# Up slabs beside the scatter: both parts of x in one matmul of 512 columns

## The chip, the cores and the metric

The kernel runs on one core of one Trainium2 chip. The metric is the device time of one execution in microseconds (us), the median of repeated runs on the same chip. Names used below: PE is TensorE (PEld its weight loads), DVE is VectorE, ACT is ScalarE, POOL is GpSimd, SP is SyncE, whose queue issues nearly all DMA transfers. PSUM banks hold 512 float32 columns on 128 partitions.

## The reference, cut to what matters

The program is a network of two blocks on 256 tokens of width 1024, batch 1. The change touches the PEER layer of the first block, a layer of 128 x 128 = 16384 single-neuron experts:

```python
q = (t @ w_q).reshape(T, PEER_HEADS, 2, PEER_HALF)
s = einsum('thsd,hskd->thsk', q, sub_keys)           # 8 heads, 2 sides, 128 keys
...                                                  # top 16 per side, top 16 of the 256 pairs
experts, gates                                       # (T, 128) numbers of experts and their gates
u = expert_u[eb]
act = gelu(einsum('td,tkd->tk', xb, u)) * gb
out = einsum('tk,tkd->td', act, expert_v[eb])
```

The kernel does not gather. It computes gelu(x U) for all 16384 experts and all tokens, multiplies it with a matrix G that holds the gates of the chosen experts and zero elsewhere, and multiplies the product with all of V. The outputs and weights are float32.

## The kernel before, in words

All weights stream through a ring of four slabs of 128 x 1024 float32 (`raw`). Each slab is split in two parts with the precision that a fast matmul takes: ACT copies it into `whi` (`split_hi`, L237, signal `hi_ready`), DVE subtracts to give `wlo` (`split_lo`, L245, signal `lo_ready`). The activations x are split likewise into `xhi` and `xlo`, the two halves of one buffer `x2`. A product x w is then the sum of three: whi xhi, whi xlo and wlo xhi.

An "up" slab turns the 1024 features into 128 outputs for 256 tokens. `up` (L273 to L275) does it in 24 matmuls of 256 columns, three for each of eight feature tiles, all added up in the first half of one of two banks. `up_halves` (L294, L298), which the feed-forward layers use, does it in 16: for each feature tile `whi` against a view of 512 columns that holds `xhi` and `xlo` side by side ("long", `xhi` into the first half of the bank, `xlo` into the second), then for each tile `wlo` against `xhi`, 256 columns into the second half ("short"). Whoever reads the bank must add its halves. `up_halves` needs `hi_ready` for its first half and `lo_ready` for its second; `up` needs `lo_ready` at once. Both raise `slabs_done` with their last matmul, and the bank is given back by `up_evac`.

The PEER layer has 128 up slabs. During the first 63 (E1 = 63) DVE and POOL choose the experts. During the next 64 (`SCAT`), the stage of this change, G is built for four tokens per slab ("the scatter"): for each token DVE writes a one-hot column times the gate into one of two buffers HOT1 (`one_token`, L1755, signal `hot_a`), for four tokens at once one-hot columns into HOT2 (`four_tokens`, L1761, `hot_b`), and PE multiplies the two (L1522, `pair`, two tokens at a time, `hot_free`) into banks 2 and 3, from which ACT copies into `arena` (`g_out`, L1587, `g_evac`). The last up slab stands alone. Then 128 "down" slabs multiply with V (L338 to L340), for which DVE forms the product with G (`prod`, L1793), ACT its high part (L1606) and DVE its low part (L1800).

The order of work in one step of the scatter is written out by hand for each engine, and each engine works through its list in order:

- PE: 12 matmuls of the up slab, tokens 0 and 1 (`pair` half 0), 12 matmuls, tokens 2 and 3 (`pair` half 1).
- ACT: `split_hi` of a later slab, `g_out`, `gelu` (L1559) of the slab just done, from the bank into `HR` (its profile name is h), with the signal `up_evac`.
- DVE: `one_token` 0 and 1, `split_lo` of the slab three ahead, `one_token` 2 and 3, `four_tokens` of the next step. `one_token` waits on `hot_free` for the matmul of two tokens earlier.
- SP: `load` of the slab seven ahead (it waits for that ring slot's `lo_ready`), then the store of the gelu's result into `act_spill` (L1861, waits on `up_evac`). The results of the last four keys stay in `HR`.

Three small transfers are issued by POOL after the down slabs (L2338 to L2340), each with a semaphore of its own. They are waited for by PE ahead of a transpose (L1983), by DVE ahead of the masks of the next layer, and by DVE at the very end.

Of the kernel before, what the change touches and what calls it, by code (L numbers as in the profile page):

```python
# [18 lines left out]
ACT = mybir.ActivationFunctionType  # L19
ALU = mybir.AluOpType  # L20
# [111 lines left out]
def build(nc, t):  # L132
    ctx = ExitStack()
    with ctx:
# [72 lines left out]
        def at(n0, i, r, U):  # L207
            return n0 + r + i * U
# [71 lines left out]
                    between()  # L280
            last.then_inc(slabs_done, 1)

        def up_halves(pe, n0, u0, i, r, U, uU=None, x_ready=None):


            n, u = at(n0, i, r, U), at(u0, i, r, U if uU is None else uU)
            q, b = slot(n0, r), (u0 + r) % 2
            pe.wait_ge(hi_ready, n + 1)
            pe.wait_ge(up_evac, u + 1)

            def long(k):
                w = slice(q * 1024 + k * P, q * 1024 + (k + 1) * P)
                both = x2[:, :].rearrange("p (s c) -> p s c", s=2)[:, :, k * SEQ:(k + 1) * SEQ]
                return nc.tensor.matmul(bank[b][:, :], whi[:, w], both, start=k == 0, stop=k == KT - 1)  # L294

            def short(k, stop):
                w = slice(q * 1024 + k * P, q * 1024 + (k + 1) * P)
                return nc.tensor.matmul(bank[b][:, SEQ:2 * SEQ], wlo[:, w], xhi[:, k * SEQ:(k + 1) * SEQ],  # L298
                                        start=False, stop=stop, skip_group_check=True)

            if x_ready is not None:
                pe.wait_ge(lo_ready, n + 1)
                for k in range(KT):
                    pe.wait_ge(nlo_done, x_ready + k + 1)
                    if k == KT - 1:
                        short(k, False)
                    last = long(k)
                    if k < KT - 1:
                        short(k, False)
            else:  # L310
                for k in range(KT):
                    long(k)
                pe.wait_ge(lo_ready, n + 1)
                for k in range(KT):
                    last = short(k, k == KT - 1)
            last.then_inc(slabs_done, 1)
# [1160 lines left out]
        def spill_sem(q):  # L1477
            return s(f"act_moved{q}")
# [4 lines left out]
        def pe_peer(pe):  # L1483
            turn_pe(pe, T_WQ)
            up(pe, N_WQ, U_WQ, 0, 0, 4, SEQ, x_ready=lo_base(T_WQ))
            steps(pe, 15, 4, lambda i, r: up(pe, N_WQ + 1, U_WQ + 1, i, r, 4, SEQ))

            pe.wait_ge(s("keys_in"), 16)
            for tt in range(TT):
                for hs in range(2 * PH):  # L1490
                    if tt == 0 and hs % 4 == 0:
                        pe.wait_ge(up_evac, U_WQ + hs + 4 + 2)
                    last = nc.tensor.matmul(bank[score_bank(4 * tt + hs // 4)][:, (hs % 4) * P:(hs % 4 + 1) * P],
                                            QT[:, hs * SEQ + tt * P:hs * SEQ + (tt + 1) * P],
                                            KEY[:, hs * KEYS:(hs + 1) * KEYS], start=True, stop=True)
                    if hs % 4 == 3:
                        last.then_inc(s("scores"), 1)
            pe.wait_ge(s("scores_in"), 6)
            steps(pe, COLS_AT, 4, lambda i, r: up(pe, N_U, U_U, i, r, 4, SEQ))

            pe.wait_ge(s("gates"), 1)
            for tt in range(TT):
                for x, src in enumerate((II[:, (2 * tt) * NHK:(2 * tt + 1) * NHK],
                                         II[:, (2 * tt + 1) * NHK:(2 * tt + 2) * NHK],
                                         GATE[:, tt * NHK:(tt + 1) * NHK])):
                    last = nc.tensor.transpose(bank[4 + x // 2][:, (x % 2) * SEQ + tt * P:(x % 2) * SEQ + (tt + 1) * P],
                                               src, ident[:, :])
            last.then_inc(s("cols_tr"), 1)
            for k in range(COLS_AT, E1):
                up(pe, N_U + k, U_U + k, 0, 0, 4, SEQ)  # L1510

            def pair(i, r, half):

                for x in range(TPS // 2):
                    y = half * (TPS // 2) + x
                    tokens = i * (4 * TPS) + r * TPS + y + 1
                    pe.wait_ge(s("hot_a"), tokens)
                    if y == 0:
                        pe.wait_ge(s("hot_b"), i * 4 + r + 1)
                        pe.wait_ge(s("g_evac"), i * 4 + r + 1)  # L1520
                    o = bank[2 + r % 2][:, y * P:(y + 1) * P]
                    nc.tensor.matmul(o, HOT1[:, y % 2 * P:(y % 2 + 1) * P],  # L1522
                                     HOT2[r % 2][:, y * P:(y + 1) * P].bitcast(F32),
                                     start=True, stop=True).then_inc(s("hot_free"), 1)

            def step(i, r):
                up(pe, N_U + E1, U_U + E1, i, r, 4, SEQ, between=lambda: pair(i, r, 0))
                pair(i, r, 1)

            pe.sem_inc(s("hot_free"), TPS)  # L1530
            steps(pe, SCAT, 4, step)
            up(pe, N_U + KEYS - 1, U_U + KEYS - 1, 0, 0, 4, SEQ)
            down_pe(pe, N_V, D_V, KEYS)

        def act_peer(act, chain):
# [45 lines left out]
            def g_out(i, r):  # L1581
# [5 lines left out]
                nc.scalar.activation(dst, bank[2 + r % 2][:, 0:TPS * KEYS].rearrange("p (t k) -> p t k", k=KEYS),  # L1587
                                     ACT.Copy).then_inc(s("g_evac"), 1)

            split_hi(act, N_U + E1 + AHEAD, 0, 0, 4)  # L1590
            gelu(N_U + E1, U_U + E1, 0, 0)

            def step2(i, r):
                split_hi(act, N_U + E1 + 1 + AHEAD, i, r, 4)
                g_out(i, r)
                gelu(N_U + E1 + 1, U_U + E1 + 1, i, r)

            steps(act, SCAT - 1, 4, step2)
            g_out(0, SCAT - 1)

            def y_step(n0, d0, i, r):
# [17 lines left out]
        def dve_peer(dve, chain):  # L1619
# [138 lines left out]
            def four_tokens(k0, i, r):  # L1758
# [4 lines left out]
                                        c4.unsqueeze(2).to_broadcast([P, TPS, P]),  # L1763
                                        ALU.is_equal).then_inc(s("hot_b"), 1)

            def step(i, r):
                one_token(i, r, 0)
                one_token(i, r, 1)
                split_lo(dve, N_U + E1 + AHEAD, i, r, 4)
                one_token(i, r, 2)  # L1770
                one_token(i, r, 3)
                four_tokens(1, i, r)
# [4 lines left out]
            for y in range(TPS):  # L1777
                one_token(last // 4, last % 4, y)
                if y == 1:
                    split_lo(dve, N_U + KEYS - 2 + AHEAD, 0, 0, 4)  # L1780

            def prod(k0, i, r):

                k = at(k0, i, r, 4)
                q, b = (k0 + r) % 4, (D_V + k0 + r) % 2
                if isinstance(k, int) and k < KEPT:
                    dve.wait_ge(up_evac, U_U + KEYS - KEPT + k + 1 + 2)
                else:
                    dve.wait_ge(spill_sem(q), rounds(k0, i, r, 4) * 16 + 16 + 16 * (KEYS // 4 - 1))
                dve.wait_ge(y_lo, at(D_V + k0, i, r, 4) - 1)  # L1790
# [48 lines left out]
        def sp_peer_loads(sp):  # L1839
# [14 lines left out]
            def act_dram(i, r, k0=0):  # L1854
                k = at(k0, i, r, 4)
                return t["act_spill"][k] if isinstance(k, int) else \
                    t["act_spill"][bass.ds(k, 1)].rearrange("a p c -> (a p) c")

            def put(i, r):
                sp.wait_ge(up_evac, at(U_U, i, r, 4) + 1 + 2)  # L1860
                sp.dma_start(act_dram(i, r), HR[:, r * SEQ:(r + 1) * SEQ]).then_inc(spill_sem(r), 16)  # L1861

            def store(i, r):
                load(sp, N_U + lead, i, r, 4)
                put(i, r)

            steps(sp, KEYS - 2 * KEPT, 4, store)
            for r in range(KEPT):
                store(KEYS // 4 - 2, r)
            for k in range(KEYS - KEPT, KEYS):  # L1870
                load(sp, N_U + lead + k, 0, 0, 4)

# [73 lines left out]
        def pe_hgrn(pe):  # L1946
# [32 lines left out]
                    nc.tensor.matmul(bank[4 + hc // 4][:, (hc % 4) * P:(hc % 4 + 1) * P], a, b,  # L1979
                                     start=True, stop=True).then_inc(s("level_mm"), 1)  # L1980

            pe.wait_ge(s("onr_in"), 16)
            nc.tensor.transpose(bank[7][:, 0:P], ONR, ident[:, :]).then_inc(s("onr_tr"), 1)  # L1983
            pe.wait_ge(up_evac, U_HG + 16 + 2)
            wide(0)
# [171 lines left out]
        def dve_hgrn(dve, chain):  # L2157
# [109 lines left out]
            dve.wait_ge(up_evac, U_HG + 16 + 2)  # L2267
            dve.wait_ge(s("q_silu"), 1)
            dve.wait_ge(s("scores_zero"), 1)
            dve.wait_ge(s("masks"), 16)  # L2270
            split(0)
            q_side(0)
            split(1)
# [61 lines left out]
        def pool_hgrn(pool):  # L2335
            split_lo_pool(pool, N_V + KEYS - 2 + AHEAD)
            pool.wait_ge(y_new, KEYS)
            pool.dma_start(GROW, t["final_norm"]).then_inc(s("last_row"), 16)  # L2338
            pool.dma_start(MASK, t["tables"][:, TAB_LEVEL:TAB_LEVEL + len(LEVELS) * P]).then_inc(s("masks"), 16)
            pool.dma_start(ONR, t["hg_out_norm"]).then_inc(s("onr_in"), 16)  # L2340
            nc.gpsimd.memset(PP, 0.0).then_inc(s("scores_zero"), 1)

        FFN = ((N_FF0, U_FF0, D_FF0, T_FF0), (N_FF1, U_FF1, D_FF1, T_FF1))
# [400 lines left out]


        def dve_output(dve):
            dve.wait_ge(s("last_row"), 16)
            turn_dve_out(dve, GROW)

        def pe_block2(pe):  # L2750
# [196 lines left out]
```

## Time and profile before

| | us |
|---|---|
| median of 3 runs | 1697.04 (1697.02 to 1697.94) |
| the profiled execution | 1697.7 |
| its span (first to last instruction) | 1695.9 |
| busy in the span: PE | 1664.8 |
| busy: DVE | 1286.7 |
| busy: ACT | 1031.6 |
| busy: POOL | 114.5 |

The profile is of one execution. A view of groups gives, for each line, the busy time, the mean of one instruction, and the idle time of its engine just ahead with what ended it. A timeline gives start and length of each instruction; matmuls are pipelined, so that one starts well before the one ahead has ended, and the distance between starts is what an instruction costs. A mean granted clock of 1.00 is the higher level of TensorE's clock. The scatter lies between 476 and 718 us of the span.

### The profile page before, as it was taken

The numbers are of one execution on the slowest core, as the hardware profiler recorded it, in microseconds if no ns is written. First come the engines' busy times: TensorE is split into PE (matmuls) and PEld (weight loads), VectorE is DVE, ScalarE is ACT, GpSimd is POOL, SyncE is SP. The second block draws the span as 40 slices with busy tenths as digits, with TensorE's granted clock in tenths as the row PEclk, the third lists the DMA queues.
The fourth block names the chain that finished last, engine by engine and source line by source line (L and its number), as shares of the span: only waits on it lengthen the run. The fifth ranks groups of instructions, "written<-read, shape, count | busy, mean of one in ns | idle before, by whom it ended". The sixth has DMA issues, their size and how long they took to land.

```text
span 1695.9 us, 34377 instructions
## 1 busy us (share of the span) xinstructions
PE 1664.8 (98%) x10835; PEld 1505.4 (89%) x10835; DVE 1286.7 (76%) x2365; ACT 1031.6 (61%) x1628; POOL 114.5 (7%) x102
## 2 busy tenths in 40 slices
PE   8999999999999999999999999999999999999998
PEld 7998889999999999988888888898888888878886
DVE  6866773899977777777777777789777777977776
ACT  7766655776556666654545455665576657766665
POOL 0024300344100000000000000100000000000000
PEclk9999999999999999999999999999999999999999
DMA  5543355777765555477787777542445564246563
GB/s 204 179 150 97 117 204 179 201 225 224 242 202 175 170 174 178 164 232 243 239 277 240 244 241 240 184 152 78 158 162 188 194 189 153 100 152 196 190 193 112
DMA packets 113405, 315.62 MB, mean 186 GB/s; under 512 B 12640, under 2 KB 44768, under 8 KB 112960
## 3 DMA queue, kind: packets, MB, share of 16 engines
q1 hardware_dynamic: 112032, 310.43, 56.5%
q0 software_dynamic: 848, 4.00, 0.7%
q8 instruction: 36, 0.59, 0.1%
q10 hardware_dynamic: 464, 0.40, 0.1%
q14 instruction: 25, 0.20, 0.0%
HBM read 296.43 MB, written 18.35 MB: 186 GB/s over the span
## 4 chain that ended last, share of the span: by engine, by line
PE 94%; DVE 2%; ACT 2%; issue 1%; DMA 1%; ACTq 0%; DVEq 0%; POOL 0%; POOLq 0%
PE bank L273 12%; PE bank L274 12%; PE bank L275 12%; PE bank L338 11%; PE bank L339 11%; PE bank L340 11%; PE bank L294 9%; PE bank L298 5%; PE bank L1522 3%; PE bank L1979 2%; PE bank L330 1%; PE bank L332 1%; PE bank L331 1%; DMA iota<-in_iota 1%; DVE h L510 0%
## 5 line engine op out<-in xcount | busy, mean ns | idle before, releaser
L245 DVE TENSOR_TENSOR wlo<-raw,whi 128x1024 fp32r<-128x1024 f32 x499 | 612.4, 1230 | 132.1 <-ACT whi L237 119.6
L237 ACT ACTIVATE whi<-raw 128x1024 fp32r<-128x1024 f32 x524 | 550.1, 1052 | 19.9 <-PE bank L332 14.0
L273 PE MATMUL bank<-x,whi 128*128 128x256 f32 (+1 forms) x1728 | 506.1, 293 | 1.5 <-DVE x L713 0.7
L275 PE MATMUL bank<-x,wlo 128*128 128x256 f32 (+1 forms) x1728 | 491.1, 284 | 0.0
L274 PE MATMUL bank<-x,whi 128*128 128x256 f32 (+1 forms) x1728 | 490.5, 284 | 0.0
L273 PEld LDWEIGHTS bank<-x,whi 128*128 128x128 f32 x1728 | 330.6, 191 | 5.2 <-issue 3.6
L274 PEld LDWEIGHTS bank<-x,whi 128*128 128x128 f32 x1728 | 331.3, 192 | 0.1
L275 PEld LDWEIGHTS bank<-x,wlo 128*128 128x128 f32 x1728 | 330.3, 191 | 0.0
L338 PE MATMUL bank<-whi,yhi 128*128 128x512 f32 x816 | 319.4, 391 | 0.8 <-DVE ylo L2319 0.7
L339 PE MATMUL bank<-wlo,yhi 128*128 128x512 f32 x816 | 318.2, 390 | 0.0
L340 PE MATMUL bank<-whi,ylo 128*128 128x512 f32 x816 | 317.6, 389 | 0.0
L338 PEld LDWEIGHTS bank<-whi,yhi 128*128 128x128 f32 x816 | 153.4, 188 | 33.5 <-issue 1.2
L340 PEld LDWEIGHTS bank<-whi,ylo 128*128 128x128 f32 x816 | 153.2, 188 | 32.4
L339 PEld LDWEIGHTS bank<-wlo,yhi 128*128 128x128 f32 x816 | 153.4, 188 | 29.4
L294 PE MATMUL bank<-x,whi 128*128 128x512 f32 x704 | 177.4, 392 | 0.9 <-DVE x L713 0.7
L1606 ACT ACTIVATE yhi<-h 128x256 fp32r<-128x256 f32 x128 | 53.4, 417 | 170.5 <-PE bank L340 167.1
L294 PEld LDWEIGHTS bank<-x,whi 128*128 128x128 f32 x704 | 129.2, 188 | 27.1 <-issue 1.2
L1559 ACT ACTIVATE h<-bank 128x256 f32<-128x256 f32 x128 | 49.0, 383 | 150.0 <-PE bank L275 149.7
L1800 DVE TENSOR_TENSOR ylo<-h,yhi 128x256 fp32r<-128x256 f32 x128 | 54.4, 425 | 66.5 <-ACT yhi L1606 66.3
L298 PEld LDWEIGHTS bank<-x,wlo 128*128 128x128 f32 x704 | 96.9, 190 | 6.9
L298 PE MATMUL bank<-x,wlo 128*128 128x256 f32 x704 | 100.2, 282 | 0.0
L1755 DVE TENSOR_SCALAR h<-iota,h 128x128 f32<-128x128 f32 x256 | 76.9, 343 | 22.9 <-PE bank L1522 22.9
(321 smaller groups left out, 1718.1 us busy)
## 6 DMA issues: line engine op xcount, KB each, us to landing
raw<-in_stream SPq DMA_DIRECT2D x524, 512.0 KB, 3.6
act_spill<-h SPq DMA_DIRECT2D x124, 128.0 KB, 3.3
h<-act_spill SPq DMA_DIRECT2D x124, 128.0 KB, 3.9
h<-in_x SPq DMA_DIRECT2D x2, 512.0 KB, 4.6
arena<-in_keys POOLq DMA_DIRECT2D x1, 1024.0 KB, 6.2
h_spill<-h SPq DMA_DIRECT2D x1, 1024.0 KB, 7.6
arena<-h_spill POOLq DMA_DIRECT2D x1, 1024.0 KB, 6.9
arena<-in_g_final POOLq DMA_DIRECT2D x1, 512.0 KB, 8.8
```

The source lines that it names most:

```text
L237: nc.scalar.activation(whi[:, q * 1024:(q + 1) * 1024], raw[:, q * 1024:(q + 1) * 1024], ACT.Copy).then_inc(hi_ready, 1)
L245: nc.vector.tensor_tensor(wlo[:, q * 1024:(q + 1) * 1024], raw[:, q * 1024:(q + 1) * 1024], whi[:, q * 1024:(q + 1) * 1024].bitcast(F32), ...
L273: nc.tensor.matmul(bank[b][:, 0:T], whi[:, w], xhi[:, x], start=k == 0, stop=False)
L274: nc.tensor.matmul(bank[b][:, 0:T], whi[:, w], xlo[:, x], start=False, stop=False)
L275: last = nc.tensor.matmul(bank[b][:, 0:T], wlo[:, w], xhi[:, x], start=False, stop=k == KT - 1)
L294: return nc.tensor.matmul(bank[b][:, :], whi[:, w], both, start=k == 0, stop=k == KT - 1)
L298: return nc.tensor.matmul(bank[b][:, SEQ:2 * SEQ], wlo[:, w], xhi[:, k * SEQ:(k + 1) * SEQ], start=False, stop=stop, skip_group_check=True)
L338: nc.tensor.matmul(o, yhi[:, y], whi[:, w], start=first, stop=False, skip_group_check=True)
L339: nc.tensor.matmul(o, yhi[:, y], wlo[:, w], start=False, stop=False, skip_group_check=True)
L340: return nc.tensor.matmul(o, ylo[:, y], whi[:, w], start=False, stop=True, skip_group_check=True)
L1755: nc.vector.tensor_scalar(HOT1[:, y % 2 * P:(y % 2 + 1) * P], iota[:, :], c1(I1T), c1(GT_COLS), ALU.is_equal, ALU.mult).then_inc(s("hot_a" ...
L1800: nc.vector.tensor_tensor(ylo[:, yq * SEQ:(yq + 1) * SEQ], PRD[:, yq * SEQ:(yq + 1) * SEQ], yhi[:, yq * SEQ:(yq + 1) * SEQ].bitcast(F32), ...
```

## The change

The 64 up slabs of the scatter go from `up` to `up_halves`. The first pair of tokens stands between the long and the short matmuls, the second behind the slab. The bank is now emptied in three operations: ACT copies the second half into `HR` (`half_out`), DVE adds the first half (`half_sum`, which gives the bank back through `up_evac`), and ACT applies Gelu in `HR` (`half_gelu`, signal `u_act`), one step later in its list. SP's store of these keys waits on `u_act`, and so does `prod` for three of the four keys that stay in `HR`. The three transfers of POOL share one semaphore `hg_in`, and its waiters wait for all three.

```diff
         def up_halves(...)
             else:
                 for k in range(KT):
                     long(k)
+                if between:
+                    between()
                 pe.wait_ge(lo_ready, n + 1)
                 for k in range(KT):
                     last = short(k, k == KT - 1)
...
             def step(i, r):                      # PE
-                up(pe, N_U + E1, U_U + E1, i, r, 4, SEQ, between=lambda: pair(i, r, 0))
+                up_halves(pe, N_U + E1, U_U + E1, i, r, 4, between=lambda: pair(i, r, 0))
                 pair(i, r, 1)
...
+            def half_out(k0, i, r):              # ACT
+                q = (k0 + r) % 4
+                act.wait_ge(slabs_done, at(N_U + k0, i, r, 4) + 1 + RING)
+                act.wait_ge(spill_sem(q), rounds(k0, i, r, 4) * 16 + 16)
+                nc.scalar.activation(HR[:, q * SEQ:(q + 1) * SEQ], bank[(U_U + k0 + r) % 2][:, SEQ:2 * SEQ], ACT.Copy)\
+                    .then_inc(s("u_half"), 1)
+            def half_gelu(k0, i, r):
+                q = slice((k0 + r) % 4 * SEQ, ((k0 + r) % 4 + 1) * SEQ)
+                act.wait_ge(up_evac, at(U_U + k0, i, r, 4) + 1 + 2)
+                nc.scalar.activation(HR[:, q], HR[:, q], ACT.Gelu).then_inc(s("u_act"), 1)
             split_hi(act, N_U + E1 + AHEAD, 0, 0, 4)
-            gelu(N_U + E1, U_U + E1, 0, 0)
+            half_out(E1, 0, 0)
             def step2(i, r):
                 split_hi(act, N_U + E1 + 1 + AHEAD, i, r, 4)
                 g_out(i, r)
-                gelu(N_U + E1 + 1, U_U + E1 + 1, i, r)
+                half_gelu(E1, i, r)
+                half_out(E1 + 1, i, r)
             steps(act, SCAT - 1, 4, step2)
+            half_gelu(E1 + SCAT - 1, 0, 0)
             g_out(0, SCAT - 1)
...
+            def half_sum(k0, i, r):              # DVE
+                q = slice((k0 + r) % 4 * SEQ, ((k0 + r) % 4 + 1) * SEQ)
+                dve.wait_ge(s("u_half"), at(k0 - E1, i, r, 4) + 1)
+                nc.vector.tensor_tensor(HR[:, q], HR[:, q], bank[(U_U + k0 + r) % 2][:, 0:SEQ], ALU.add)\
+                    .then_inc(up_evac, 1)
             def step(i, r):
                 one_token(i, r, 0)
                 one_token(i, r, 1)
                 split_lo(dve, N_U + E1 + AHEAD, i, r, 4)
+                half_sum(E1, i, r)
                 one_token(i, r, 2)
                 one_token(i, r, 3)
                 four_tokens(1, i, r)
...                                              # after the last step's four tokens
+            half_sum(E1 + last, 0, 0)
...
             def store(k0, i, r):                 # SP
                 load(sp, N_U + lead + k0, i, r, 4)
+                if k0 < E1:
+                    sp.wait_ge(up_evac, at(U_U + k0, i, r, 4) + 1 + 2)
+                else:
+                    sp.wait_ge(s("u_act"), at(k0 - E1, i, r, 4) + 1)
...
-            pe.wait_ge(s("onr_in"), 16)
+            pe.wait_ge(s("hg_in"), 48)
...                                              # likewise "masks" and "last_row" on DVE
-            pool.dma_start(GROW, t["final_norm"]).then_inc(s("last_row"), 16)
+            pool.dma_start(GROW, t["final_norm"]).then_inc(s("hg_in"), 16)
...                                              # likewise MASK and ONR
```

## Rows read from the trace of the kernel before

**Rows 1.** The page, parts 1 and 4: busy time, chain by engine
```profile
PE 1664.8 (98%) x10835; PEld 1505.4 (89%) x10835; DVE 1286.7 (76%) x2365; ACT 1031.6 (61%) x1628; POOL 114.5 (7%) x102
PE 94%; DVE 2%; ACT 2%; issue 1%; DMA 1%; ACTq 0%; DVEq 0%; POOL 0%; POOLq 0%
```
**Rows 2.** Busy time by stage: PE, PEld, DVE, ACT, POOL, clock, DMA share, GB/s
```profile
476.00:720.00 244.00, 244.00 (x2078) 244.00 (x2078) 189.94 (x386) 151.28 (x195) 0.00 (x0) 1.00 0.53 175
```
**Rows 3.** Waits of DVE, 476 to 720 us: total, times, longest
```profile
DVE h L1755 <- PE bank L1522: 22.9, 62, 0.4
```
**Rows 4.** Timeline of one scatter step on PE: start, length
```profile
560.15 0.36 PE L273 MATMUL bank<-x,whi 128*128 128x256 f32 x1
560.35 0.28 PE L274 MATMUL bank<-x,whi 128*128 128x256 f32 x1
560.47 0.28 PE L275 MATMUL bank<-x,wlo 128*128 128x256 f32 x1
...
563.42 0.28 PE L275 MATMUL bank<-x,wlo 128*128 128x256 f32 x1
563.54 0.61 PE L1522 MATMUL bank<-ylo,h 128*128 128x128 f32 x4
563.91 0.36 PE L273 MATMUL bank<-x,whi 128*128 128x256 f32 x1
```
**Rows 5.** Timeline of the same step on ACT and DVE
```profile
563.74 0.38 ACT L1559 ACTIVATE h<-bank 128x256 f32<-128x256 f32 x1 [1.33 <-PE bank L275]
...
561.44 1.22 DVE L245 TENSOR_TENSOR wlo<-raw,whi 128x1024 fp32r<-128x1024 f32 x1 [0.48 <-ACT whi L237]
562.59 0.60 DVE L1755 TENSOR_SCALAR h<-iota,h 128x128 f32<-128x128 f32 x2
```
**Rows 6.** Groups by line, 476 to 720 us: busy, mean ns, idle before
```profile
L1755 DVE TENSOR_SCALAR h<-iota,h 128x128 f32<-128x128 f32 x256 | 76.9, 343 | 22.9 <-PE bank L1522 22.9
```
**Rows 7.** Timeline of a feed-forward layer, where up_halves runs
```profile
1305.35 1.98 PE L294 MATMUL bank<-x,whi 128*128 128x512 f32 x8
1307.16 1.11 PE L298 MATMUL bank<-x,wlo 128*128 128x256 f32 x8
1308.11 2.00 PE L294 MATMUL bank<-x,whi 128*128 128x512 f32 x8
1308.40 0.38 ACT L2396 ACTIVATE arena<-bank 128x256 f32<-128x256 f32 x1 [1.79 <-PE bank L298]
1308.81 0.42 DVE L2439 TENSOR_TENSOR arena<-arena,bank 128x256 f32<-128x256 f32 x1 [0.94 <-ACT arena L2396]
```
**Rows 8.** Timeline of the end of the scatter and the first down slab
```profile
717.70 0.61 PE L1522 MATMUL bank<-yhi,h 128*128 128x128 f32 x4
718.35 1.09 ACT L1587 ACTIVATE arena<-bank 128x512 f32<-128x512 f32 x1
720.44 0.42 DVE L1800 TENSOR_TENSOR ylo<-h,yhi 128x256 fp32r<-128x256 f32 x1 [0.54 <-ACT yhi L1606]
720.78 0.42 DVE L1793 TENSOR_TENSOR h<-h,arena 128x256 f32<-128x256 f32 x1
721.02 0.46 PE L338 MATMUL bank<-whi,yhi 128*128 128x512 f32 x1
```
**Rows 9.** POOL's last small transfer with time to landing, and its reader
```profile
arena<-in_hg_out_norm POOLq DMA_DIRECT2D x1, 64.0 KB, 5.2
L1983 PE MATMUL bank<-ident,arena x1: 272/272/272, 1122.7 to 1122.7; 128*128 128x128 f32 x1
```
**Rows 10.** Busy time by stretch, and matmuls at the lower clock (columns as rows 2)
```profile
125.00:129.00 4.00, 4.00 (x22) 4.00 (x23) 0.00 (x0) 1.39 (x2) 2.76 (x1) 0.57 0.00 0
1684.00:1690.00 6.00, 4.08 (x18) 3.03 (x17) 4.25 (x8) 4.74 (x12) 0.00 (x0) 1.00 0.00 0
125.76 0.41 PE L275 MATMUL bank<-x,wlo 128*128 128x256 f32 x1
125.97 0.41 PE L273 MATMUL bank<-x,whi 128*128 128x256 f32 x1
```

More of the change, by code:

```diff
@@ L281, in up, with up_halves @@
             last.then_inc(slabs_done, 1)
-        def up_halves(pe, n0, u0, i, r, U, uU=None, x_ready=None):
+        def up_halves(pe, n0, u0, i, r, U, uU=None, x_ready=None, between=None):
             n, u = at(n0, i, r, U), at(u0, i, r, U if uU is None else uU)
@@ L1786, in prod @@
                 if isinstance(k, int) and k < KEPT:
-                    dve.wait_ge(up_evac, U_U + KEYS - KEPT + k + 1 + 2)
+                    dve.wait_ge(s("u_act"), SCAT - KEPT + 1 + k + 1) if k < KEPT - 1 else \
+                        dve.wait_ge(up_evac, U_U + KEYS + 2)
                 else:
@@ L1857, in act_dram, with store @@
                     t["act_spill"][bass.ds(k, 1)].rearrange("a p c -> (a p) c")
[L1859 to L1869, printed above, removed]
+            def store(k0, i, r):
+                load(sp, N_U + lead + k0, i, r, 4)
+                if k0 < E1:
+                    sp.wait_ge(up_evac, at(U_U + k0, i, r, 4) + 1 + 2)
+                else:
+                    sp.wait_ge(s("u_act"), at(k0 - E1, i, r, 4) + 1)
+                q = (k0 + r) % 4
+                sp.dma_start(act_dram(i, r, k0), HR[:, q * SEQ:(q + 1) * SEQ]).then_inc(spill_sem(q), 16)
+            steps(sp, E1 - 3, 4, lambda i, r: store(0, i, r))
+            for k in (E1 - 3, E1 - 2, E1 - 1, E1):
+                store(k, 0, 0)
+            steps(sp, KEYS - 2 * KEPT - E1 - 1, 4, lambda i, r: store(E1 + 1, i, r))
+            for k in range(KEYS - 2 * KEPT, KEYS - KEPT):
+                store(k, 0, 0)
             for k in range(KEYS - KEPT, KEYS):
@@ L2269, in dve_hgrn @@
             dve.wait_ge(s("scores_zero"), 1)
-            dve.wait_ge(s("masks"), 16)
+            dve.wait_ge(s("hg_in"), 48)
             split(0)
@@ L2337, in pool_hgrn @@
             pool.wait_ge(y_new, KEYS)
-            pool.dma_start(GROW, t["final_norm"]).then_inc(s("last_row"), 16)
-            pool.dma_start(MASK, t["tables"][:, TAB_LEVEL:TAB_LEVEL + len(LEVELS) * P]).then_inc(s("masks"), 16)
-            pool.dma_start(ONR, t["hg_out_norm"]).then_inc(s("onr_in"), 16)
+            pool.dma_start(GROW, t["final_norm"]).then_inc(s("hg_in"), 16)
+            pool.dma_start(MASK, t["tables"][:, TAB_LEVEL:TAB_LEVEL + len(LEVELS) * P]).then_inc(s("hg_in"), 16)
+            pool.dma_start(ONR, t["hg_out_norm"]).then_inc(s("hg_in"), 16)
             nc.gpsimd.memset(PP, 0.0).then_inc(s("scores_zero"), 1)
@@ L2746, in dve_output @@
         def dve_output(dve):
-            dve.wait_ge(s("last_row"), 16)
+            dve.wait_ge(s("hg_in"), 48)
             turn_dve_out(dve, GROW)
```

## The prediction

> **What bounds the kernel now.** I read the page first: TensorE is busy for 98% of the span and holds 94% of the chain that ended last [rows 1], so what is saved or lost on PE in any stage shows one for one in the time. Then the busy time of the scatter, 476 to 720 us: PE and its weight loads are busy without a gap at the higher clock (1.00, the 2.4 GHz level), while DVE is busy for 189.94 us and ACT for 151.28 us of the 244 [rows 2]. Per slab (64 of them) that is 2.97 us of DVE and 2.36 us of ACT beside 3.76 us of PE. No wait of PE stands in this stretch; the other engines wait for PE. DVE's tokens wait 22.9 us in 62 waits for a pair's matmul [rows 3], and the gelu waits 1.33 us of a step for the slab's last matmul [rows 5]. PE alone sets the end here, and the question is whether that stays so.
>
> **What PE gains.** In the step shown, matmuls of 256 columns start 0.12 us apart (560.35 to 560.47), the first behind a pair costs 0.08 more (560.15 to 560.35), a pair is 0.37 (563.54 to 563.91), and the step is 3.76 (560.15 to 563.91) [rows 4]. In the feed-forward layers, where the same two loops run, eight long matmuls take 1.81 us (1305.35 to 1307.16) and eight short ones 0.95 (1307.16 to 1308.11) [rows 7]. The new step on PE alone: 1.81 + 0.08, pair 0.37, 0.95 + 0.08, pair 0.37, together 3.66 us. That is 0.10 less than 3.76, and 64 x 0.10 = 6 us less in all.
>
> **What PE loses: a circle of waits.** The second pair needs tokens 2 and 3 from DVE. Before, DVE makes them behind split_lo, at 562.59, and they are ready (by 563.19) 0.35 us ahead of the pair at 563.54 [rows 4, 5]. In the changed list half_sum of the same slab stands between split_lo and token 2. half_sum waits for half_out, and half_out waits for `slabs_done` of this very slab, the signal of its last short matmul. DVE works in order, so tokens 2 and 3 can't be begun until the slab has ended, ACT has copied and DVE has added. PE meanwhile stands before the second pair, and the next slab stands behind that pair. No buffer covers it: HOT1 has two buffers and a spare bank is there, but the order on DVE puts the whole chain behind the slab's end. The length of the chain, counted from the start L of the last short matmul:
>
> - to the start of half_out: 0.32 us, as the gelu today (563.42 to 563.74) [rows 4, 5]; a feed-forward copy starts 0.41 behind its last short matmul (1308.11 less 0.12, to 1308.40) [rows 7]. I take 0.34.
> - half_out, a copy of 256 columns out of a bank, to the start of half_sum: 0.41 us (1308.40 to 1308.81) [rows 7].
> - half_sum itself is 0.42 us [rows 7]; the next independent operation starts 0.34 behind its start, as one product behind another of the same shape (720.44 to 720.78) [rows 8].
> - token 2: 0.343 us [rows 6]; token 3 ends 0.26 us later (two take 0.60) [rows 5].
> - from DVE's end to PE: 0.16 us at 720.86 to 721.02 [rows 8]. I take 0.12 as the middle between this and the immediate start that a waiting queue could show.
>
> Token 2 is thus ready at L + 0.34 + 0.41 + 0.34 + 0.34 = L + 1.43, token 3 at L + 1.69. The matmul of token 3 starts at L + 1.81, its two passes take half of a pair, 0.19, and the next slab begins at L + 2.00. Unhindered it begins at L + 0.12 + 0.37 = L + 0.49. The stall is 1.51 us a step. From a slab's first matmul to L it is 1.89 + 0.37 + 0.91 = 3.17 us (the short ones to the start of the last: 0.83, and 0.08). The period becomes 3.17 + 2.00 = 5.17 us instead of 3.76: 1.41 more.
>
> The lower bound of the stall: the shortest of every link (0.32, 0.41, 0.34, 0.343, 0.26, then nothing to PE, passes 0.19) gives 1.86 - 0.49 = 1.37. The upper: 0.41 + 0.41 + 0.42 (no overlap between the two DVE operations) + 0.343 + 0.26 + 0.16 + 0.19 + 0.08 (first matmul after a gap) = 2.27, less 0.49 = 1.78.
>
> **How often.** The loop runs 63 times with half_sum ahead of token 2. The 64th step makes all its tokens first, so it only has the gain. 63 x 1.41 = 88.8, less 0.1.
>
> **The end of the stage.** Today g_out of the last step starts 0.77 us behind the start of the last matmul of its slab (the pair starts at 717.70, so that matmul at 717.58; g_out at 718.35), and 2.67 us later the first down slab starts without a gap on PE (721.02) [rows 8]. In the new list half_gelu stands ahead of that last g_out: L + 0.34 + 0.41 + 0.42 + 0.03 for the hand-over and 0.33 for a Gelu in `HR` make L + 1.53 instead of L + 0.77, and the chain to the first down slab is as long as before. That is 0.75 us more, once; between 0 and 1.
>
> **What the rest of the change costs.** In the new circle DVE has 2.97 + 0.42 = 3.39 us of work a step and ACT 2.36 + 0.42 = 2.78 (three operations of about 0.4 where there was one of 0.38 are a copy and a Gelu on ACT and a sum on DVE), both under 5.17, and even under the 3.66 of the unhindered PE. ACT's g_out waits for the pair, at about L + 2.3, ends at L + 3.4, and half_gelu at L + 3.8; half_out of the next slab is wanted at L + 5.5. If that slack of 1.7 us were gone, ACT would be the next to be late. SP stores a key when half_gelu is done instead of when the gelu is, some 3 us later, and its next load stands behind this store; but the load fetches a slab for four steps on, 20 us, and DMA was busy for 0.53 of the stage [rows 2]. The Gelu on ACT follows copies as it did before; I count no load of a table (0, and none is in the stage today). Starting a slab on `hi_ready` instead of `lo_ready` can gain nothing where PE never waits for the slab. The shared semaphore `hg_in` makes the first reader wait for three transfers; the last takes 5.2 us to land, issued by 1070, and its reader on PE runs at 1122.7 [rows 9]. Some 48 us cover it: 0.
>
> **The sum.** The profiled execution took 1697.7 us with a span of 1695.9, so 1.8 lie around it. 1695.9 + 88.8 - 0.1 + 0.75 = 1785.4 of span and 1787.2 with what lies around it. The median of the runs is 0.7 below the profiled execution, so I forecast 1786.5 us. By the bounds of the stall, less the 0.10 gained: 63 x 1.27 = 80 and 63 x 1.68 = 106, so 1777 to 1804.
>
> **Rival 1, the other side: faster.** PE isn't held, because tokens 2 and 3 reach it in time, and the time is 1697.0 - 6 = 1691. The mechanism is DVE's place in the list: the point from which it decides is that half_sum starts 0.95 us or more ahead of the second pair (0.34 to token 2 and 0.60 for both tokens). For it speak only the free times of DVE (0.79 us a step) and ACT. Against it: half_sum would then start ahead of the last short matmul that it must wait for, two hand-overs later. It could be true only if I had misread whose slab is waited for, this step's or the one before.
>
> **Rival 2, the clock.** PE would stand still for 1.5 of every 5.2 us, sixty-three times, where today it has no gap. If the granted clock falls, matmuls of 256 columns start 0.21 us apart instead of 0.12, as in the stretch from 125 to 129 us, where the clock's mean is 0.57, mostly the 1.2 GHz level [rows 10]. The 3.66 us of a step grow by 0.21/0.12, at most 2.7 us. In all steps that is 1786 + 63 x 2.7 = 1956, in half of them 1871. For it: a stall in every step of a long stage is new to this trace. Against it: near the end, where PE is busy for 4.08 of 6 us, the granted clock is 1.00 throughout [rows 10], a busy share of 68% against the 71% here. The Trainium skill, "TensorE: Matmul & The Clock Gate" (A second HAM failure mode: psum-queue depth-cycling), warns that small idle times between groups of matmuls, repeated in every iteration, can make the clock swing between its two levels; by that rule the time is this rival's and not my forecast's. The row at 1684 us speaks against it, though it is a single gap.
>
> **How the numbers follow.** The stall as worked out: 0.90. Rival 1: 0.04. Rival 2: 0.05. Something that costs or saves less than 0.2%, for instance a stall about as long as the gain: 0.01. What a measurement of this kernel can tell from no change is about 0.2%, 3.4 us. The time is that of the likeliest case, 1786.5. The range takes the bounds 1777 to 1804 and some more for links that no row shows in this combination (a wait with a register's value inside a loop on DVE, 0.1 us a step either way, 6 us): 1769 to 1808. Slower 0.95, same 0.01, faster 0.04.
>
> **What would show it.** In the changed profile, a wait of PE's L1522 for DVE's token (line of `one_token`) or its weight load, some 63 times, 1.2 to 1.7 us each and about 90 us in total; DVE idle ahead of half_sum, released by ACT's half_out; a scatter of about 330 us instead of 241; long matmuls 0.226 us apart and short ones 0.12; the clock at 1.00. The down stage and all behind it should be as before but for the shift. I am wrong if PE shows no gap ahead of the second pair (rival 1), if the starts of short matmuls lie 0.21 us apart (rival 2), or if the first down slab starts late by more than a microsecond.

## The result: 95 us slower, by a stall ahead of the second pair of each step

The changed kernel takes 1792.32 us (1792.11 to 1793.05, 4 runs) against 1697.18 us before, a ratio of 1.056 (95% interval 1.0545 to 1.0576). The forecast was 1786.5 us, range 1769 to 1808. The profiled execution has a span of 1790.5 us.

The page of the changed kernel, parts 1 and 4, answers to [rows 1]:

```profile
PE 1681.0 (94%) x10323; PEld 1483.8 (83%) x10323; DVE 1299.8 (73%) x2429; ACT 1053.4 (59%) x1692; POOL 114.5 (6%) x102
PE 90%; DVE 4%; ACT 3%; issue 2%; DMA 1%; DVEq 1%; ACTq 0%; POOL 0%; POOLq 0%
```

PE is busy for 94% instead of 98% and has 90% of the last chain instead of 94%; DVE and ACT have 4% and 3% of it instead of 2% each. The scatter and the down stage behind it by windows, columns as in [rows 2]:

```profile
476.00:815.00 339.00, 261.64 (x1564) 224.24 (x1564) 204.94 (x450) 172.65 (x257) 0.00 (x0) 1.00 0.39 126
815.00:1160.00 345.00, 344.44 (x1521) 284.93 (x1520) 251.73 (x383) 174.91 (x257) 1.10 (x2) 1.00 0.74 243
```

All of the loss is in the scatter: 339 us where it was 244, and PE is busy for 261.64 us of them. The first down slab starts at 816.12 us instead of 721.02, which is 95.1 us later. The granted clock is 1.00. DMA is busy for 0.39 of the stretch instead of 0.53, and no wait of PE, DVE or ACT in it is for a transfer. The waits (total, times, longest):

```profile
DVE h L1789 <- ACT h L1598: 131.7, 64, 2.4
ACT h L1598 <- PE bank L298: 123.0, 64, 2.2
PEld bank L1524 <- DVE h L1774: 89.1, 63, 1.5
PE bank L1524 <- DVE h L1774: 76.2, 63, 1.3
...
PEld bank L294 <- issue: 3.9, 15, 0.3
```

Lines have moved: L1524 is the pair's matmul, L1774 `one_token`, L1789 `half_sum`, L1598 `half_out`. The first four rows, read upwards, are a circle: the pair waits for a token, the token stands behind `half_sum`, which waits for `half_out`, which waits for the slab's last short matmul, and the next slab stands behind the pair. PE's wait occurs 63 times, once for each step that has half_sum ahead of token 2. One step in the timeline (start, length), with the next slab in the last row:

```profile
584.47 1.20 PE L298 MATMUL bank<-x,wlo 128*128 128x256 f32 x8
...
585.70 0.38 ACT L1598 ACTIVATE h<-bank 128x256 f32<-128x256 f32 x1 [2.13 <-PE bank L298]
...
586.12 0.42 DVE L1789 TENSOR_TENSOR h<-h,bank 128x256 f32<-128x256 f32 x1 [2.32 <-ACT h L1598]
586.46 0.60 DVE L1774 TENSOR_SCALAR h<-iota,h 128x128 f32<-128x128 f32 x2
...
586.85 0.75 PE L1524 MATMUL bank<-ylo,h 128*128 128x128 f32 x4 [1.19 <-DVE h L1774]
...
587.35 0.48 PE L294 MATMUL bank<-x,whi 128*128 128x512 f32 x1
```

The group of eight short matmuls is 1.20 long, and a single short one takes 0.28 in the profile, so the last starts at 585.39 (L). half_out follows at L + 0.31, half_sum 0.42 later, token 2 another 0.34, the pair at L + 1.46 and the next slab at L + 1.96. Four periods in a row, from first long matmul to first long matmul on PE:

```profile
576.70 2.07 PE L294 MATMUL bank<-x,whi 128*128 128x512 f32 x8
...
582.17 2.10 PE L294 MATMUL bank<-x,whi 128*128 128x512 f32 x8
...
587.35 2.09 PE L294 MATMUL bank<-x,whi 128*128 128x512 f32 x8
...
592.62 2.09 PE L294 MATMUL bank<-x,whi 128*128 128x512 f32 x8
...
597.79 2.09 PE L294 MATMUL bank<-x,whi 128*128 128x512 f32 x8
```

They are 5.47, 5.18, 5.27 and 5.17 us, a pattern that comes back with the loop's four steps. The plain period is the 5.17 of the forecast. Two things were not in it: 0.30 us once in four, and 0.10 us once in four. In the whole stage each of the two comes 15 times; the 0.30 goes with the 15 waits of the weight loads for "issue" in the list above.

### The profile page after: what moved, and what is told of

Same layout as the page of the kernel before. It is cut to its first block, busy times and chain, and to the rows that moved or that the text cites. A ratio compares the mean times of both kernels' runs of the same rounds, so it can differ in the third digit from the quotient of the medians.

```text
span 1790.5 us, 33577 instructions
## 1 busy us (share of the span) xinstructions
PE 1681.0 (94%) x10323; PEld 1483.8 (83%) x10323; DVE 1299.8 (73%) x2429; ACT 1053.4 (59%) x1692; POOL 114.5 (6%) x102
## 4 chain that ended last, share of the span: by engine, by line
PE 90%; DVE 4%; ACT 3%; issue 2%; DMA 1%; DVEq 1%; ACTq 0%; POOL 0%; POOLq 0%
PE bank L294 16%; PE bank L340 10%; PE bank L341 10%; PE bank L342 10%; PE bank L298 8%; PE bank L273 8%; PE bank L275 8%; PE bank L274 8%; PE bank L1524 4%; PE bank L2012 2%; ACT h L1598 1%; DVE h L1774 1%; PE bank L332 1%; PE bank L334 1%; PE bank L333 1%
## 5 line engine op out<-in xcount | busy, mean ns | idle before, releaser
L273 PE MATMUL bank<-x,whi 128*128 128x256 f32 (+1 forms) x1216 | 349.9, 288 | 2.0 <-DVE x L715 1.0
L275 PE MATMUL bank<-x,wlo 128*128 128x256 f32 (+1 forms) x1216 | 345.4, 284 | 0.0
L274 PE MATMUL bank<-x,whi 128*128 128x256 f32 (+1 forms) x1216 | 345.0, 284 | 0.0
L294 PE MATMUL bank<-x,whi 128*128 128x512 f32 x1216 | 311.2, 397 | 2.0 <-DVE x L715 0.7
L294 PEld LDWEIGHTS bank<-x,whi 128*128 128x128 f32 x1216 | 220.6, 188 | 47.5 <-issue 5.1
L273 PEld LDWEIGHTS bank<-x,whi 128*128 128x128 f32 x1216 | 231.9, 191 | 5.9 <-issue 4.2
L274 PEld LDWEIGHTS bank<-x,whi 128*128 128x128 f32 x1216 | 232.1, 191 | 0.1
L275 PEld LDWEIGHTS bank<-x,wlo 128*128 128x128 f32 x1216 | 231.9, 191 | 0.0
L298 PE MATMUL bank<-x,wlo 128*128 128x256 f32 x1216 | 176.6, 286 | 0.0
L298 PEld LDWEIGHTS bank<-x,wlo 128*128 128x128 f32 x1216 | 161.9, 190 | 6.9
L1789 DVE TENSOR_TENSOR h<-h,bank 128x256 f32<-128x256 f32 x64 | 27.0, 421 | 131.7 <-ACT h L1598 131.7
L1598 ACT ACTIVATE h<-bank 128x256 f32<-128x256 f32 x64 | 24.6, 384 | 123.0 <-PE bank L298 123.0
```

Source lines behind the costliest of these rows:

```text
L273: nc.tensor.matmul(bank[b][:, 0:T], whi[:, w], xhi[:, x], start=k == 0, stop=False)
L274: nc.tensor.matmul(bank[b][:, 0:T], whi[:, w], xlo[:, x], start=False, stop=False)
L275: last = nc.tensor.matmul(bank[b][:, 0:T], wlo[:, w], xhi[:, x], start=False, stop=k == KT - 1)
```

## Experiments

Two explanations stand against each other. Theory A is the circle of waits. Theory B is that the added work or the shared bank slows the step wherever the sum stands.

**The sum behind the tokens.**

```diff
-                half_sum(E1, i, r)
                 one_token(i, r, 2)
                 one_token(i, r, 3)
                 four_tokens(1, i, r)
+                half_sum(E1, i, r)
```

> The changed kernel with half_sum moved behind four_tokens, the last of DVE's step instead of ahead of token 2; nothing else. Theory A (a circle of waits: slab end, copy, sum, token 2, second pair): the tokens no longer wait for the slab, PE has no gap, a step takes 3.66 us, and the time is that of before less 64 x 0.10 plus 0.7 at the end of the stage, 1697.2 - 6.4 + 0.7 = 1691.5 us (1689 to 1694). Theory B (the added work and the reads of the bank by two engines make DVE or ACT too slow for the step, wherever the sum stands): DVE still holds PE, and the time stays above 1740.

Measured: 1694.33 us (11 runs), a ratio to before of 0.9983 (0.9974 to 0.9992). One instruction moved by three places takes away 98 us. B falls: no work was taken out, and PE has no wait in the scatter. A holds, but the gain is 2.9 us instead of 5.7, and the time lies just above the expected range of 1689 to 1694. The timeline on PE says where the rest is:

```profile
558.87 2.09 PE L294 MATMUL bank<-x,whi 128*128 128x512 f32 x8
560.80 0.61 PE L1524 MATMUL bank<-ylo,h 128*128 128x128 f32 x4
561.16 1.19 PE L298 MATMUL bank<-x,wlo 128*128 128x256 f32 x8
562.19 0.61 PE L1524 MATMUL bank<-ylo,h 128*128 128x128 f32 x4
562.56 2.09 PE L294 MATMUL bank<-x,whi 128*128 128x512 f32 x8
564.49 0.61 PE L1524 MATMUL bank<-yhi,h 128*128 128x128 f32 x4
564.85 1.19 PE L298 MATMUL bank<-x,wlo 128*128 128x256 f32 x8
565.88 0.61 PE L1524 MATMUL bank<-yhi,h 128*128 128x128 f32 x4
566.28 1.88 PE L294 MATMUL bank<-x,whi 128*128 128x512 f32 x7
```

The long part takes 1.93 us (558.87 to 560.80), not 1.89. With 1.03 for the short part and two pairs a step is 3.69 us, 0.07 below 3.76. The period from 562.56 to 566.28 is 3.72; in the starts of the pairs each fourth period is about 0.06 longer than 3.69. So 64 x 0.07 = 4.5, less 15 x 0.06 = 0.9, less 0.7 at the end of the stage, gives 2.9, as measured.

**The sum in its place, for the slab before.**

```diff
                 split_lo(dve, N_U + E1 + k0 + AHEAD, i, r, 4)
-                half_sum(E1, i, r)
+                if summed:
+                    half_sum(E1 + k0 - 1, i, r)  # k0 is 1 in the loop
                 one_token(i, r + k0, 2)
...
+            step(0, 0, 0, False)             # the first step has no sum
...                                          # the loop of 62, and one more sum at the end
```

> The changed kernel with half_sum in its place between split_lo and token 2, but for the slab of the step before; the first step has none and the last two sums stand behind one another at the end. Theory A: whose slab is waited for decides, not the place, so no circle: about 1691.5 us; DVE's step of about 3.2 us of starts has only 0.1 to 0.3 us of slack ahead of the second pair here, so up to 1697 if that slack is gone. Theory B: work stands ahead of token 2 as in the changed kernel, so well above 1740.

Measured: 1696.42 us (10 runs), ratio 0.9996 (0.9987 to 1.0005). It is whose slab is waited for that decides, not the place in the list. The trace has no wait of PE that it puts down to another engine, but each fourth period is some 0.2 us longer than 3.69, against 0.06 with the sum last. That takes most of the gain. A plain step and a long one:

```profile
562.27 0.42 DVE L1789 TENSOR_TENSOR h<-h,bank 128x256 f32<-128x256 f32 x1
...
563.16 0.61 PE L1524 MATMUL bank<-ylo,h 128*128 128x128 f32 x4
...
563.53 2.09 PE L294 MATMUL bank<-x,whi 128*128 128x512 f32 x8
...
566.20 0.60 DVE L1774 TENSOR_SCALAR h<-iota,h 128x128 f32<-128x128 f32 x2
...
566.85 0.61 PE L1524 MATMUL bank<-yhi,h 128*128 128x128 f32 x4
...
567.41 2.12 PE L294 MATMUL bank<-x,whi 128*128 128x512 f32 x8
```

From the pair to the next slab it is 0.37 us in the plain step and 0.56 in the long one, although both tokens of the long one are ready (566.80) before the pair starts. The long step is the one behind which PE's loop goes back to its start, so the place speaks for the end of PE's loop and against late tokens. No run of this version has PE written out, so this is argued and not shown.

**The wait alone.**

```diff
                 split_lo(dve, N_U + E1 + AHEAD, i, r, 4)
+                dve.wait_ge(slabs_done, at(N_U + E1, i, r, 4) + 1 + RING)
                 one_token(i, r, 2)
```

> The kernel before with one wait more and no other change: DVE waits for the end of the slab in work ahead of token 2 (the matmuls are the 24 of before, no copy, no sum). Theory A: the shortest form of the circle. From the start of the last matmul 0.32 us to DVE, 0.34 for token 2, 0.05 to PE: the second pair starts at 0.71 instead of 0.12, token 3 adds some 0.05, so 0.64 a step, 63 times 40 us, and 4.5 more where the loop's end is no longer covered: 1742 us (1738 to 1750). Theory B: no work is added, so 1697 us.

Measured: 1762.72 us (4 runs), ratio 1.0386 (1.037 to 1.0402). B fails again, for one wait without work costs 65 us. But A is wrong by 21 us in the size. The timeline of this kernel:

```profile
605.84 0.28 PE L275 MATMUL bank<-x,wlo 128*128 128x256 f32 x1
606.16 0.38 ACT L1559 ACTIVATE h<-bank 128x256 f32<-128x256 f32 x1 [2.10 <-PE bank L275]
606.40 0.60 DVE L1755 TENSOR_SCALAR h<-iota,h 128x128 f32<-128x128 f32 x2 [1.88 <-PE bank L275]
...
606.80 0.75 PE L1522 MATMUL bank<-ylo,h 128*128 128x128 f32 x4 [0.68 <-DVE h L1755]
...
607.30 0.36 PE L273 MATMUL bank<-x,whi 128*128 128x256 f32 x1
```

ACT answers the same matmul 0.32 us behind its start, DVE's token only 0.56 behind. The token's own wait and a register operation for its column number (93 ns in the profile) stand between.

**The wait alone, DVE written out.** The same kernel with the 63 steps of DVE as straight code:

```diff
-            steps(dve, SCAT - 1, 4, step)
+            for k in range(SCAT - 1):
+                step(0, k)
```

> The kernel of e2_wait_alone with DVE's 63 scatter steps written out, so that its waits and column numbers are constants and no register operation stands between the wait for the slab's end and token 2. e2_wait_alone came out at 1762.7 instead of 1742: token 2 starts 0.56 us behind the last matmul's start, where ACT starts at 0.32. Theory E (the wait is followed by a register operation and a second wait, some 0.2 us, bare here and hidden under half_sum in the changed kernel): token 2 starts at 0.32 to 0.40, the time is 63 x 0.2 = 13 us less, 1750 us. Theory F (DVE hears of a matmul's end later than ACT does, whatever follows): no difference, 1762.7.

Measured: 1748.03 us (5 runs), ratio 1.0295 (1.0281 to 1.0309).

```profile
603.98 0.28 PE L275 MATMUL bank<-x,wlo 128*128 128x256 f32 x1
604.29 0.38 ACT L1559 ACTIVATE h<-bank 128x256 f32<-128x256 f32 x1 [2.13 <-PE bank L275]
604.29 0.60 DVE L1755 TENSOR_SCALAR h<-iota,h 128x128 f32<-128x128 f32 x2 [1.65 <-PE bank L275]
...
604.70 0.55 PEld L1522 LDWEIGHTS bank<-yhi,h 128*128 128x128 f32 x4 [0.64 <-DVE h L1755]
604.70 0.74 PE L1522 MATMUL bank<-yhi,h 128*128 128x128 f32 x4 [0.44 <-DVE h L1755]
```

With constants DVE starts with ACT, 0.24 us earlier, and 63 x 0.24 = 15 us is the difference measured (14.7). Theory E holds, F falls. The trace of the wait alone shows the same by itself: DVE's last three steps stand behind its loop, with constants, and there the period is 4.49 us instead of 4.73. The time also falls into the range that the wait alone was expected in, 1738 to 1750. Of the 6 us that are left to 1742, some 5 lie in the pair, which costs 0.50 up to the next slab (606.80 to 607.30) where I had taken 0.42. In the changed kernel the time of the register operation and the second wait lies under half_sum: from half_sum to token 2 it is 0.34 us there, as between two plain DVE operations [rows 8].

**The sum between the two tokens.**

```diff
-                half_sum(E1, i, r)
                 one_token(i, r, 2)
+                half_sum(E1, i, r)
                 one_token(i, r, 3)
```

> The changed kernel with half_sum between token 2 and token 3. Theory A: the matmul of token 2 runs under the chain, and only token 3 stands behind it, ready where token 2 was; the next slab starts 0.26 to 0.30 us earlier, 63 x 0.27 = 17 us, so 1775 us (1772 to 1778). Theory B: the same work on each engine, so as the changed kernel, 1792 us.

Measured: 1777.25 us (4 runs), ratio 1.0469 (1.0453 to 1.0485). PE's wait for the token, 76.2 us in the changed kernel, falls:

```profile
PE bank L1524 <- DVE h L1774: 62.1, 63, 1.1
```

The stall shortens by what is taken out of the circle, one token's share of DVE's time, and by no more: 15.1 us, or 0.24 a step (0.26 to 0.30 expected).

**PE written out.** The changed kernel with the same edit on PE's loop, `for k in range(SCAT): step(0, k)`.

> The changed kernel with PE's 64 scatter steps written out instead of a loop of 16 times four; DVE, ACT and SP keep their loops. In the changed trace one period of four is 5.47 us instead of 5.17, with 0.26 us of idle time of the weight loads put down to issue. Theory C (the loop's end on PE, once hidden behind queued matmuls, is bare behind a stall): the long periods go, 15 x 0.30 = 4.5 us less, 1787.8 us. Theory D (the 0.3 us come from DVE's or ACT's loop): no difference, 1792.3.

Measured: 1787.81 us (5 runs), ratio 1.0536 (1.0521 to 1.055), so 4.5 us less. The 0.30 us is the end of PE's loop. The timeline still has 0.10 us once in four steps:

```profile
600.89 2.09 PE L294 MATMUL bank<-x,whi 128*128 128x512 f32 x8
...
606.06 2.08 PE L294 MATMUL bank<-x,whi 128*128 128x512 f32 x8
...
610.83 0.74 PE L1524 MATMUL bank<-yhi,h 128*128 128x128 f32 x4 [1.28 <-DVE h L1775]
...
611.33 2.07 PE L294 MATMUL bank<-x,whi 128*128 128x512 f32 x8
...
616.49 2.09 PE L294 MATMUL bank<-x,whi 128*128 128x512 f32 x8
```

In the step from 606.06 to 611.33 PE's wait for the token is 1.28 us instead of 1.19. In the changed kernel's trace it is the hand-over from PE to ACT that is longer in that step: 0.41 us (590.56 to 590.97) instead of 0.31. This comes to 15 x 0.10 = 1.5 us. PE's loop is not its cause, for here PE has none. The step that would be the 16th of them (798.42 to 803.59 in the changed kernel's trace) takes 5.17 us; PE is still in its loop there, while DVE and ACT are in their last three steps, behind their loops. So the 0.10 goes with the loop of ACT or of DVE; which of the two it is, no run tells.

**One semaphore for the three small transfers, on the kernel before.**

```diff
-            pe.wait_ge(s("onr_in"), 16)
+            pe.wait_ge(s("hg_in"), 48)
...                                              # likewise the two waits of DVE and POOL's three transfers
```

> The kernel before with the shared semaphore of the three small transfers alone. The last lands some 48 us ahead of its first reader: no difference, 1697.2 us (within 0.5). If one of them landed late, up to 5 us more.

Measured: 1696.69 us (11 runs), ratio 0.9996 (0.9987 to 1.0005): no difference.

**The last gelu behind the last copy of G**, with the sum behind the tokens.

```diff
             steps(act, SCAT - 1, 4, step2)
-            half_gelu(E1 + SCAT - 1, 0, 0)
             g_out(0, SCAT - 1)
+            half_gelu(E1 + SCAT - 1, 0, 0)
```

> The changed kernel with half_sum behind four_tokens (as e1_sum_last), and at the end of the stage the last half_gelu behind the last g_out instead of ahead of it. Theory A prices the late g_out at 0.7 us (first down slab 4.15 us behind the last matmul of slab 63 instead of 3.44), so 0.7 us less than e1_sum_last. If the first down slab then waits for something else, no difference to it.

Measured: 1693.64 us (11 runs), ratio 0.9979 (0.997 to 0.9988). That is 0.7 us less than with the sum last alone, by the size expected, but the two intervals overlap, so the times don't prove it. The traces agree with it: with the sum last PE waits 0.56 us ahead of the first down slab, and here it has no such wait.

**Written out on PE, then on all three engines**, both on the kernel just told.

> e7_sum_last_gelu_last with PE's 64 scatter steps written out. In e1_sum_last each fourth period is 3.75 instead of 3.69 us. If that is PE's loop end (theory C, shorter here because the queue is fuller), 15 x 0.06 = 0.9 us less than e7: 1692.7 us. If it is another engine's, as e7, 1693.6.

> e9 with DVE's and ACT's 63 scatter steps written out as well. If PE is bound by its matmuls alone there, no difference to e9, 1692.7 us; if the fetch of the longer code costs, slower by what the loads of instructions take, some us.

Measured: 1693.16 us (10 runs), ratio 0.9972 (0.9962 to 0.9981), and 1693.04 us (8 runs), ratio 0.9973 (0.9962 to 0.9983). In the trace of the first, the periods in the scatter are 3.68 or 3.69 us throughout, without the longer fourth, which supports theory C. Four slabs in a row:

```profile
561.97 2.09 PE L294 MATMUL bank<-x,whi 128*128 128x512 f32 x8
...
565.66 2.09 PE L294 MATMUL bank<-x,whi 128*128 128x512 f32 x8
...
569.34 2.09 PE L294 MATMUL bank<-x,whi 128*128 128x512 f32 x8
...
573.03 2.09 PE L294 MATMUL bank<-x,whi 128*128 128x512 f32 x8
```

The 0.9 us itself is too small to be told by the times, and the second brings nothing more. These are the fastest versions found, some 4.5 us below the kernel before.

## Why the prediction was right, and where its sizes were off

- **What bounds the kernel:** borne out. PE set the end before, and the 95.1 us by which the stage became longer are the 95.1 us of the whole. The forecast's wait of about 90 us in 63 parts is found on the weight loads (89.1 us, longest 1.5). On PE it is only 76.2 us, less than the loss, since a matmul's modelled end reaches into the wait. By starts the stall is 1.34 us ahead of the pair (L + 1.46 instead of L + 0.12) and 0.13 behind it (0.50 instead of 0.37), together 1.47, where the forecast had 1.51.
- **The circle of waits:** the mechanism is shown by two runs that keep all the work and lose the stall (sum last, sum one step late) and by one that has the stall without the work (wait alone). Rival 1, that the tokens come in time, was tied to the slab of the step before being waited for and to a half_sum 0.95 us or more ahead of the pair. The sum one step late is this case: half_sum starts 0.89 us ahead of the pair (562.27 to 563.16), PE has no wait, and the time is 1696.4 us; with the sum last it is 1694.3. Neither reaches rival 1's 1691.
- **The links:** to half_out 0.31 (taken 0.34), to half_sum 0.42 (0.41), to token 2 0.34 (0.34), the pair's start L + 1.46 (L + 1.55), the next slab L + 1.96 (L + 2.00). The end of token 2 to PE was 0.05 (token 2 ends at 586.80, the pair starts at 586.85) where I had taken 0.12, but the pair then costs 0.50 up to the next slab where I had 0.45.
- **PE's gain:** mis-sized. The forecast had 0.10 us a step (3.66 us instead of 3.76); with the stall gone it is 0.07, because the long part takes 1.93 us behind a pair and not 1.89, and the step is 3.69. In the changed kernel the period is nevertheless 5.17, as the way around the circle is 0.04 shorter than forecast (L + 1.96 instead of L + 2.00) and cancels the 0.04.
- **The sum:** 95.1 us measured, 89.5 forecast (1786.5 from 1697.0). The term that failed is the count of 63 equal steps. The end of PE's loop adds 0.30 us once in four steps, 15 times, 4.5 us (the written-out PE shows it), and the slower hand-over 0.10 us 15 times, 1.5 us. Together 6.0, where 5.6 us were missing. The whole by the rows: 63 x 1.47 = 92.6, less 64 x 0.07 = 4.5, plus 4.5, 1.5 and 0.7 at the end of the stage, 94.8. I had bounded hand-overs with a register's value, but on DVE, and had not thought of the loop's end on an engine that stalls.
- **The end of the stage:** right in size. The last rows of the stage in the changed kernel, against [rows 8]:

```profile
811.05 1.19 PE L298 MATMUL bank<-x,wlo 128*128 128x256 f32 x8
...
813.48 1.07 ACT L1589 ACTIVATE arena<-bank 128x512 f32<-128x512 f32 x1
...
816.12 0.47 PE L340 MATMUL bank<-whi,yhi 128*128 128x512 f32 x1 [0.56 <-DVE ylo L1829]
```

  The last short matmul starts at 811.96, g_out 1.52 behind it (forecast 1.53) and the first down slab 4.16 behind it, where it was 3.44: 0.72 us for a forecast of 0.75. PE waits 0.56 for it.
- **Rival 2, the clock:** not seen. PE stood idle for 1.2 us in each of 63 steps and the mean granted clock of the stage was 1.00, the higher level. The Trainium skill, "TensorE: Matmul & The Clock Gate" (A second HAM failure mode: psum-queue depth-cycling), describes a kernel in which small idle times between groups of matmuls make the clock swing; this trace, with 76.2 us of waits in 63 places, shows no such swing.
- **The costs put at nothing:** DVE and ACT had room (the step of 3.69 us without a wait of PE holds all of their work), and the shared semaphore made no difference. Of the later stores nothing was tested alone; with the sum last they are in place and the stage runs without a wait of PE.

## What to carry to other kernels

When an operation is put into a list that an engine works through in order, ask which event it waits for, and whether anything behind it in the list is needed for that event's engine to go on. Here a sum that had a whole step of time was placed ahead of two small operations that TensorE needed at once, and its place, not its 0.42 us, cost 95 us; three places down, or in the same place for the slab before, it makes TensorE wait for no other engine, and the time is 3 us below that of the kernel before or the same. Price such a circle link by link from rows of the same hand-overs elsewhere in the trace, and then add what the steady state had hidden: ends of loops, register operations, second waits.

## What the runs showed of the hardware that I had not expected

The end of a loop on PE, which cost nothing in the kernel before, costs 0.30 us (0.33 with the wait alone) when PE has just stalled, and 0.06 us with the sum last, where it has not; with PE's loop written out the 0.30 and the 0.06 are gone. A token on DVE behind a wait starts 0.24 us later when its column and its next wait come from a register in a loop than when they are constants. And 1.2 us of idle time in each of 63 steps of 5.2 us left the granted clock at its higher level.
